# Weights in DRAM unit by unit, x and y tile by tile

### Which function is being tuned?

```python
def swiglu(x, w_gate, w_up, w_down):
    return (jax.nn.silu(x @ w_gate) * (x @ w_up)) @ w_down
...
    for i in range(DEPTH):                                   # DEPTH = 2
        x = x + FFN_RES_WEIGHT * swiglu(rms_norm(x, ffn1_norm[i]), ffn1_w_gate[i], ffn1_w_up[i], ffn1_w_down[i])
        hn = rms_norm(x, mix_norm[i])
        j = i // N_MIXERS
        if i % N_MIXERS == 0:
            m, nb = conformer_conv_mixer(hn, bufs_a[j], a_w_pw1[j], a_b_pw1[j], a_w_dw[j], a_b_dw[j],
                                         a_ln_g[j], a_ln_b[j], a_w_pw2[j], a_b_pw2[j])
            new_a.append(nb)
        else:
            m, nb = short_gated_conv_mixer(hn, bufs_b[j], b_w_in[j], b_w_conv[j], b_w_out[j])
            new_b.append(nb)
        x = x + m
        x = x + FFN_RES_WEIGHT * swiglu(rms_norm(x, ffn2_norm[i]), ffn2_w_gate[i], ffn2_w_up[i], ffn2_w_down[i])
    return rms_norm(x, final_norm), jnp.stack(new_a), jnp.stack(new_b)
```

### Which lines change?

The host lays the weights out as one tensor, unit by unit, in the order in which units are loaded; within a unit each partition's part is one run, the first 128 output columns of all row blocks and then the second 128. A unit in SBUF has the same order, so a matmul's weights are read from another place. x and y are laid out tile by tile, a partition's chunks of a tile side by side. Transfers, their order and what they wait for are the same.

```diff
-    xT = din("xT", [D, TT])
+    xT = din("xT", [128, KC * TT])
...
+    wts = din("wts", [len(UNITS), 128, SLOT_ELEMS])
-    yT = dout("yT", [D, TT])
+    yT = dout("yT", [128, KC * TT])
...
-    xsrc = xT.rearrange("(c p) t -> p c t", p=128)
-    ydst = yT.rearrange("(c p) t -> p c t", p=128)
+    def tile_chunks(dram, ti, c0, c1):
+        t0, w = TILES[ti]
+        row = dram[:, KC * t0 + c0 * w:KC * t0 + c1 * w]
+        return row.rearrange("p (c t) -> p c t", t=w)
...
+    def unit_rows(u):
+        return dict(FFN_GROUPS)[u[2]] if len(u) == 4 else KC
+
     def slot_view(u):
-        rows = dict(FFN_GROUPS)[u[2]] if len(u) == 4 else KC
-        return WR[:, SLOT[u], 0:rows * 256].rearrange("p (a b) -> p a b", a=rows)
+        rows = unit_rows(u)
+        return WR[:, SLOT[u], 0:rows * 256].rearrange("p (h k m) -> p h k m", h=2, k=rows)
...
-            e.dma_start(out=X[:, j * n:(j + 1) * n, t0:t0 + w], in_=xsrc[:, j * n:(j + 1) * n, t0:t0 + w]).then_inc(*x_in[ti, j].up(0))
+            e.dma_start(out=X[:, j * n:(j + 1) * n, t0:t0 + w], in_=tile_chunks(xT, ti, j * n, (j + 1) * n)).then_inc(*x_in[ti, j].up(0))
...
-            return [(wv[:, k, half * 128:half * 128 + 128], XN[:, k, t0:t0 + w],
+            return [(wv[:, half, k, :], XN[:, k, t0:t0 + w],
...
-                    e.dma_start(out=ydst[:, c - 1:c + 1, t0:t0 + w], in_=X[:, c - 1:c + 1, t0:t0 + w]).then_inc(*stored.up("y", ti, c))
+                    e.dma_start(out=tile_chunks(yT, ti, c - 1, c + 1), in_=X[:, c - 1:c + 1, t0:t0 + w]).then_inc(*stored.up("y", ti, c))
...
         def load_unit(u):
-            e.dma_start(out=slot_view(u), in_=unit_source(u)).then_inc(*unit_in[SLOT[u]].up(u))
+            n = unit_rows(u) * 256
+            e.dma_start(out=WR[:, SLOT[u], 0:n], in_=wts[UNITS.index(u), :, 0:n]).then_inc(*unit_in[SLOT[u]].up(u))
...
             for v in range(2):
-                c0 = half * 128
-                e.dma_start(out=slot_view(UNITS[v])[:, :, c0:c0 + 128], in_=unit_source(UNITS[v])[:, :, c0:c0 + 128]).then_inc(
+                c0 = half * KC * 128
+                e.dma_start(out=WR[:, v, c0:c0 + KC * 128], in_=wts[v, :, c0:c0 + KC * 128]).then_inc(
                     *(unit_in[v].up(UNITS[v]) if half else half_in[v].up(0)))
...
+def _pack_units(inp):
+    out = np.zeros((len(UNITS), 128, SLOT_ELEMS), np.float32)
+    for i, u in enumerate(UNITS):
+        block = _unit_block(inp, u)
+        rows = block.shape[0] // 128
+        out[i, :, 0:rows * 256] = block.reshape(rows, 128, 2, 128).transpose(1, 2, 0, 3).reshape(128, rows * 256)
+    return out
```

More of the change, by code:

```diff
@@ L564, in emit @@
     vb = nc.dram_tensor("vb", [D, SEQ], BF16, kind="Internal").ap()
-    w_gate = [w_f1g[0], w_f2g[0], w_f1g[1], w_f2g[1]]
-    w_up = [w_f1u[0], w_f2u[0], w_f1u[1], w_f2u[1]]
-    w_down = [w_f1d[0], w_f2d[0], w_f1d[1], w_f2d[1]]
-    xsrc = xT.rearrange("(c p) t -> p c t", p=128)
-    ydst = yT.rearrange("(c p) t -> p c t", p=128)
+    def tile_chunks(dram, ti, c0, c1):
+        t0, w = TILES[ti]
+        row = dram[:, KC * t0 + c0 * w:KC * t0 + c1 * w]
+        return row.rearrange("p (c t) -> p c t", t=w)
     es = contextlib.ExitStack()
@@ L860, in tensor @@
                 first = [freed.get(b), gated.at(f, j0 + n - 1, ti), unit_mark(ud)]
-                group(b, w, [(wv[:, jj, m % 2 * 128:m % 2 * 128 + 128], HB[:, jj, t0:t0 + w], first if jj == 0 else [])
+                group(b, w, [(wv[:, m % 2, jj, :], HB[:, jj, t0:t0 + w], first if jj == 0 else [])
                              for jj in range(n)], downed.up(f, gi, m, ti))
@@ L926, in tensor @@
                 first += [unit_mark(unit)]
-                group(b, w, [(wv[:, k, m % 2 * 128:m % 2 * 128 + 128], XN[:, k, t0:t0 + w], first if k == 0 else [])
+                group(b, w, [(wv[:, m % 2, k, :], XN[:, k, t0:t0 + w], first if k == 0 else [])
                              for k in range(KC)], pw2ed.up(ti, m))
@@ L945, in tensor @@
                 first = [freed.get(b), y_made.at(KC - 1, ti, "tile" if ti < NT - 1 else "samples"), unit_mark(unit)]
-                group(b, w, [(wv[:, k, m % 2 * 128:m % 2 * 128 + 128], HB[:, k, t0:t0 + w], first if k == 0 else [])
+                group(b, w, [(wv[:, m % 2, k, :], HB[:, k, t0:t0 + w], first if k == 0 else [])
                              for k in range(KC)], bouted.up(m, ti))
@@ L1453, in _pack_taps, with _unit_block, _by_tile, _from_tiles @@
     return out.reshape(128, NG * NTAP)
+def _unit_block(inp, u):
+    f = np.float32
+    if u[0] == "pw1":
+        c0 = {"a": 0, "g": 1024}[u[1]] + u[2] * 256
+        return np.asarray(inp["a_w_pw1"], f)[0][:, c0:c0 + 256]
+    if u[0] == "pw2":
+        return np.asarray(inp["a_w_pw2"], f)[0][:, u[1] * 256:u[1] * 256 + 256]
+    if u[0] == "bin":
+        c0 = {"b": 0, "c": 1024, "h": 2048}[u[1]] + u[2] * 256
+        return np.asarray(inp["b_w_in"], f)[0][:, c0:c0 + 256]
+    if u[0] == "bout":
+        return np.asarray(inp["b_w_out"], f)[0][:, u[1] * 256:u[1] * 256 + 256]
+    ffn = "ffn%d_w_" % (u[0] % 2 + 1)
+    layer = u[0] // 2
+    if u[1] == "down":
+        r0, rows = u[2], dict(FFN_GROUPS)[u[2]]
+        return np.asarray(inp[ffn + "down"], f)[layer][r0 * 128:(r0 + rows) * 128, u[3] * 256:u[3] * 256 + 256]
+    return np.asarray(inp[ffn + u[1]], f)[layer][:, u[2] * 128:u[2] * 128 + 256]
+def _pack_units(inp):
[5 more added lines that the diff above has]
+    return out
+def _by_tile(xt):
+    out = np.empty((128, KC * TT), np.float32)
+    chunks = xt.reshape(KC, 128, TT)
+    for t0, w in TILES:
+        out[:, KC * t0:KC * (t0 + w)] = chunks[:, :, t0:t0 + w].transpose(1, 0, 2).reshape(128, KC * w)
+    return out
+def _from_tiles(yt):
+    out = np.empty((KC, 128, TT), np.float32)
+    for t0, w in TILES:
+        out[:, :, t0:t0 + w] = yt[:, KC * t0:KC * (t0 + w)].reshape(128, KC, w).transpose(1, 0, 2)
+    return out.reshape(D, TT)
 def _phases(a):
@@ L1473, in _run @@
     sb = np.asarray(inp["state_conv_b"], f)[0]
[L1474 to L1479, removed]
+    shared = {"wts": _pack_units(inp)}
     in_maps = []
@@ L1486, in _run @@
         m = dict(shared)
-        m["xT"] = xt
+        m["xT"] = _by_tile(xt)
         m["consts"] = consts
@@ L1506 @@
         sl = slice(b * NSAMP, (b + 1) * NSAMP)
-        yt = np.asarray(r["yT"], f)
+        yt = _from_tiles(np.asarray(r["yT"], f))
         y_prompt[b] = _times(yt[:, :SEQ].T)
```

### What does the profiler show before the change?

How to read it: one execution, slowest core, us unless ns; L and a number is a source line. 1 busy time by engine, 2 the same in 40 slices (tenths; PEclk the granted TensorE clock), 3 DMA queues, 4 the chain that set the end, 5 groups by cost and what they waited for, 6 DMA issues and landing times.

```text
span 2358.0 us, 33647 instructions; the slowest of 8 cores (2354.9 to 2358.0 us)
## 1 busy us (share of the span) xinstructions
PE 2328.2 (99%) x14183; PEld 1293.5 (55%) x14183; DVE 938.2 (40%) x1613; ACT 577.5 (24%) x1027; POOL 447.4 (19%) x448
## 2 busy tenths in 40 slices
PE   7999999999999999999999999999999999999997
PEld 3555555555445555555555555555555555555554
DVE  3342332463687242332453323225655634223226
ACT  4301001342575101001331010114322420110124
POOL 2300000430674000000430000005200610000015
PEclk9999999999999999999999999999999999999999
DMA  9343323257302232323243233221424144224214
GB/s 201 48 51 36 45 28 43 30 73 171 69 2 37 32 49 36 45 29 44 27 50 39 32 45 42 36 36 19 56 37 41 17 57 51 28 37 51 34 25 144
DMA packets 189239, 116.45 MB, mean 49 GB/s; under 512 B 12320, under 2 KB 186560, under 8 KB 189088
## 3 DMA queue, kind: packets, MB, share of 16 engines
q0 software_dynamic: 170048, 90.66, 30.6%
q1 hardware_dynamic: 18496, 22.78, 3.5%
q10 hardware_dynamic: 544, 0.85, 0.1%
HBM read 183.29 MB, written 14.88 MB: 84 GB/s over the span
## 4 chain that ended last, share of the span: by engine, by line
PE 94%; DMA 3%; DVE 2%; ACT 1%; POOL 1%; issue 0%; SPq 0%; DVEq 0%; POOLq 0%; ACTq 0%
PE ps L801 91%; DMA arena<-xT 2%; PE ps L889 2%; DVE arena L1119 1%; DVE arena L1134 0%; DMA arena<-vb 0%; PE ps L908 0%; DMA vb<-arena 0%; ACT arena L986 0%; ACT arena L996 0%; ACT L996 0%; POOL arena L1294 0%; ACT ps L1000 0%; POOL arena L1285 0%; POOL arena L1321 0%
## 5 line engine op out<-in xcount | busy, mean ns | idle before, releaser
L801 PE MATMUL ps<-arena 128*128 128x412 bf16 (+1 forms) x12850 | 2244.9, 337 | 6.8 <-DVE arena L1119 2.5
L801 PEld LDWEIGHTS ps<-arena 128*128 128x128 bf16 x12850 | 1253.4, 98 | 998.2 <-issue 6.5
L1126 DVE TENSOR_TENSOR arena<-arena,ps 128x412 bf16<-128x412 f32 (+1 forms) x440 | 256.4, 584 | 925.5 <-ACT arena L1015 925.4
L1015 ACT ACTIVATE arena<-ps 128x412 f32<-128x412 f32 (+1 forms) x440 | 226.3, 515 | 1342.5 <-PE ps L801 1340.1
L1134 DVE SCALAR_TENSOR_TENSOR arena<-ps,arena 128x412 f32<-128x412 f32 (+1 forms) x480 | 280.4, 586 | 243.4 <-PE ps L801 243.1
L1321 POOL TENSOR_TENSOR arena<-arena 128x412 f32<-128x412 f32 (+3 forms) x222 | 236.5, 1065 | 184.8 <-ACT arena L986 170.6
L1119 DVE SCALAR_TENSOR_TENSOR arena<-arena,ps 128x412 bf16<-128x412 f32 (+3 forms) x280 | 169.8, 635 | 80.0 <-ACT ps L1000 80.0
L986 ACT ACTIVATE arena<-arena 128x412 f32<-128x412 f32 (+1 forms) x254 | 135.5, 546 | 182.9 <-DVE arena L1134 118.2
L1285 POOL DMA_DIRECT2D arena<-ffn_w_gate x43 | 38.0, 885 | 635.7 <-PE ps L801 635.7
L1285 POOL DMA_DIRECT2D arena<-ffn_w_down x48 | 41.1, 862 | 589.5 <-PE ps L801 589.5
L1285 POOL DMA_DIRECT2D arena<-ffn_w_up x43 | 38.1, 886 | 187.2 <-PE ps L801 187.2
(11 more groups left out here) (68 smaller groups left out, 422.8 us busy)
## 6 DMA issues: line engine op xcount, KB each, us to landing
arena<-ffn_w_gate POOLq DMA_DIRECT2D x43, 512.0 KB, 8.3
arena<-ffn_w_up POOLq DMA_DIRECT2D x43, 512.0 KB, 10.1
arena<-ffn_w_down POOLq DMA_DIRECT2D x32, 512.0 KB, 9.3
yT<-arena SPq DMA_DIRECT2D x16, 412.0 KB, 4.4
arena<-ffn_w_down POOLq DMA_DIRECT2D x16, 384.0 KB, 7.7
arena<-a_w_pw POOLq DMA_DIRECT2D x12, 512.0 KB, 13.2
arena<-b_w_in POOLq DMA_DIRECT2D x12, 512.0 KB, 9.0
vb<-arena SPq DMA_DIRECT2D x8, 512.0 KB, 5.0
```

Source lines behind the costliest of these rows:

```text
L801: mm = e.matmul(psum[:, b, 0:w], lhs, rhs, start=(k == 0), stop=(k == len(terms) - 1))
L1015: e.activation(out=ST[:, s, 0:w], in_=psum[:, bg, 0:w], func=AF.Silu)._wait_ge(*must(produced.at(f, j, ti))).then_inc(*silued.up(f, j, ti))
L1126: e.tensor_tensor(out=HB[:, jj, t0:t0 + w], in0=ST[:, s, 0:w], in1=psum[:, bu, 0:w], op=ALU.mult)._wait_ge(*must(silued.at(f, j, ti))).the ...
```

### What were the times without the change?

| what | value |
|---|---|
| time, median of three runs | 2360.26 us |
| the profiled execution: time, span of its slowest core | 2360.03 us, 2358.0 us |
| spans of the eight cores | 2354.9 to 2358.0 us |
| TensorE busy | 2328.2 us, 99% of the span |
| VectorE, ScalarE, GpSimd busy | 938.2, 577.5, 447.4 us |
| DMA packets, bytes | 189239, 116.45 MB |

### What happened to the run time?

The edit hardly moved the run time (+0.39%).

| what | before | after |
|---|---|---|
| time, median | 2360.26 us | 2369.46 us |
| the profiled execution: time, spans of the eight cores | 2360.03 us, 2354.9 to 2358.0 us | 2368.51 us, 2360.8 to 2366.5 us |
| mean of the eight spans | 2356.4 us | 2363.7 us |

The ratio of after to before is 1.0039, 95% interval 1.0026 to 1.0052: slower by 9.2 us, beyond the measurement's uncertainty, though far inside 2%.

A forecast was written before the change was run, and what follows sets the result against it. The prediction took TensorE to bound the kernel where nearly all time goes, with gains only at start and end: 1.6 + 1 + 2 + 1 = 5.6 us, giving 2354.7 us, range 2349.5 to 2360.5 us.

The forecast's parts named there:

- That TensorE bounds the kernel and the time stays within 2%: Whole kernel: TensorE busy 2250.64 of 2255.00 us between 90 and 2345 us; within 2% given a chance of 0.96.
- that the 150-odd weight transfers after the start are hidden, so that what is done to them is worth nothing: After the first tiles: no matmul waits for a weight, so making these transfers cheaper was worth nothing there.
- That the early weights land earlier and give back 1.6 us, and x another 1 + 2 us: Start: early weights well before 29.6 us, 1.6 us back; x tile 0 gives 1 us, tile 1 counts 2 us.
- Most of a small packet's time is not bytes: DMA queues: 68 ns for 533 written bytes on the software queue, 71 ns for 1232 on the hardware queue.
- That x packets grow from 1.6 KB to 3.3 KB and more: Start, x loads: packets were to grow to 3.3 KB and more, so that x pieces land earlier.
- That the final stores give 1 us: Last 13.00 us, DMA engines 0.81 busy: the final stores may give 1 us.
- The way named in which it could end slower: Start: longer weight packets take turns on engines tile 0's x needs, x 3 us later, 2363 us; over 2% slower 0.03.

### Why was the prediction wrong?

The main cause of the 9.2 us is the length of the weight packets: with the packets short again and everything else of the change kept, the kernel took 2364.23 us, 5.2 us less than the changed kernel's 2369.46 us. The rest is x and y tile by tile: with those put back as well it took 2360.39 us, and the kernel before 2360.75 us beside it. In the middle of the kernel the long packets cost time because the weights got ahead of a small store that somebody waits for, and at the start because the constants came late.

- **That TensorE bounds the kernel and the time stays within 2%** held: +0.39%. The forecast of 2354.7 us, range 2349.5 to 2360.5 us, failed by its sign.
- **The step that failed first: that the 150-odd weight transfers after the start are hidden, so that what is done to them is worth nothing.** They are hidden, and they did get cheaper: their queue's share of the DMA engines fell from 30.6% to 21.8%. But other transfers share the engines with them. With an eighth of the packets GpSimd issues a unit in 0.53 us in place of 0.88 us. In the kernel before, a small store of conv state by SyncE (240 KB), issued within 0.3 us of two weight units, started ahead of them and landed after 2.8 to 3.4 us. Now the weights' packets start first on every core, the store takes turns with them, and it lands after 5.9 to 8.3 us. That the shorter issue turned the order round fits every run's records; no run changed it alone. VectorE waited for that store, TensorE for VectorE (1.8 to 4.2 us on every core), and on four cores the clock then fell to 0.50, its lower level. With a second buffer, so that nobody waits for the store, and the packets as long as ever, the kernel took 2365.19 us: some 4.3 us of the loss was this one wait and its consequences. The prediction put this at nothing, without asking who else uses the engines beside a hidden transfer.
- **That the early weights land earlier and give back 1.6 us, and x another 1 + 2 us,** failed. TensorE's waits for weights fell only from 0.8 to 0.4 us in the mean of the eight cores, and its waits for the squares of the first x tiles stayed at 8.2 us. Fewer packets did not raise the rate: on each kernel's slowest core the engines moved 167 GB/s in the first 15.76 us (before 189) and 209 GB/s in the next 13.84 us (before 181). "Most of a small packet's time is not bytes" was read from a busy share, and that share did not set the pace of the start. Instead the constants came 1.9 us later, ScalarE waited 1.3 to 3.2 us for them on six cores, and by 87 us the cores stood 2.0 us behind. With only the first six units in short packets they stood 0.6 us behind, and the kernel took 2367.14 us, 2.3 us less, a difference that the time by itself does not hold clear of noise.
- **That x packets grow from 1.6 KB to 3.3 KB and more** was wrong: SyncE's queue kept its 18,496 packets, those of x and y at 1,648 or 1,664 bytes. The run in DRAM became longer, the run in SBUF did not. On GpSimd's queue the x packets held up to 4,992 bytes before and after. A layout of DRAM alone did not do what was counted on.
- **That the final stores give 1 us** had the wrong sign. The same packets to other addresses landed later: with x and y by tile and nothing else changed, the last four stores of y took 5.2 to 7.6 us over the cores, against 4.0 to 5.6 us before and 3.5 to 5.0 us in the kernel with short weight packets and y as before, and the stretch behind the last matmul was 13.2 us instead of 11.1 us (mean of the cores).
- **The way named in which it could end slower** (weight packets eight times as long take their turns on the engines that others need, 2363 us) named the right cause, long packets, and the right direction, but not the path, and its 2363 us lay outside the prediction's own range. Tile 0 of x did land 0.8 us later (median over the cores of its last landing, 10.7 to 11.5 us), but it still landed at 11.5 us with the first six units in short packets, so this delay is not shown to come from them. The constants, and above all the store in the middle of the kernel, cost the time, and the prediction priced neither.

The two causes overlap, since the time is that of the slowest core: in the changed kernel the cores end up to 5.7 us apart, and on its slowest core the stretch behind the last matmul is 11.2 us, hardly longer than before. The kernels with x and y by tile and without the wait for the store lose another 0.9 to 1.9 us at 617 us, in a wait for data that come back through DRAM; why is open.

### What carries over to other kernels?

Before making a background stream's packets longer, list the small transfers on other queues that are issued beside it and who waits for them: they can be overtaken and pay for the change even when the stream itself is hidden and gets cheaper. The same order of issue in the program does not keep the order on the DMA engines; read it from the packets. A second buffer that takes the waiter off such a transfer (here 1,920 bytes a partition, worth 4.3 us with long packets) kept the long packets harmless in this stage. Look at both ends of a transfer before counting packets, and time a new layout of an output by itself: a contiguous run in DRAM was not faster here, and for y it was slower.

### What was not expected of the hardware?

- The engines were cheaper to keep busy and no faster: a unit of 512 KB is 1,024 packets of 68 ns or 128 packets of 325 ns, 70 against 42 us of engine time by these averages, yet x tiles 1 and 2 and the first five units landed at most 0.1 us earlier, most of them about 1 us later (median over the cores); only the sixth unit and x tiles 3 and 4 came 0.8 to 1.0 us earlier. What limits the start is not settled by these runs; all eight cores load at the same time there.
- Which of two transfers issued within 0.3 us of each other came first changed with the packets of one of them: with 1,024 packets a unit the store was first on all eight cores, with 128 the weights were.
- An idle stretch of 3.9 of 6 us on core 6 was followed by the lower clock (0.50); in the stage where four cores fell to it this cost 1.2 us in the mean of the eight cores on top of the 3.1 us of the wait itself.
- Stores of y with packets of unchanged size took 5.2 to 7.6 us to land instead of 3.5 to 5.6 when a partition's row in DRAM was 66,048 bytes from the next one's instead of 8,256. The layout alone does not do it: in the changed kernel, where the cores reach their end at different times, the core whose last matmul came last stored in 3.3 us with the same layout. That the stores of the other cores take part is likely, and no run tests it. The Trainium skill ("DMA: Bandwidth & Descriptors", Latency and other measured facts) has a loss of rate with the distance between partitions' rows, measured from 512 KiB up. No run here shows whether this is the same; the mechanism is open.
